# Router logits with the tokens' rows as the stationary operand, and five small reorderings, in a one-core encoder layer with a mixture of experts

### Which function is being tuned?

```python
def expert_choice_moe(xn, router, w_gate, w_up, w_down):
    cap = CAPACITY_FACTOR * s // N_EXPERTS            # 2 * 2048 // 16 = 256
    probs = jax.nn.softmax((xn @ router), axis=-1)    # router: 1024 x 16
    aff, idx = lax.top_k(jnp.swapaxes(probs, 1, 2), cap)
    xe = xn[bidx, idx]
    hid = jax.nn.silu(xe @ w_gate) * (xe @ w_up)      # per expert, 1024 x 1024 each
    ye = (hid @ w_down) * aff[..., None]
    return jnp.zeros_like(xn).at[bidx, idx].add(ye)

def reference(x, mem, ...):
    h = x
    h = h + short_conv_mixer(rms_norm(h, norm_mix[0]), conv_w_in[0], conv_w[0], conv_w_out[0])
    h = h + memory_cross_attention(rms_norm(h, norm_xattn[0]), rms_norm(mem, norm_mem[0]), w_q, w_kv, w_o)
    h = h + expert_choice_moe(rms_norm(h, norm_ffn[0]), router, w_gate, w_up, w_down)
    return rms_norm(h, norm_final)
```

### What was edited?

Six edits, all in one kernel:

1. The router: the tile's rows (128 x 128 blocks of `q_hi` and `q_lo`) are stationary, and 32 or 16 columns of the router stream, into one bank that a product with zeros has opened. The logits come out with tokens on partitions; VectorE adds the halves. The copy to SBUF and the four turning products are gone. VectorE reads the logits ahead of the row statistics in all tiles but the last.
2. The last expert's down product goes to the first group of PSUM banks and no longer waits for the last read of the second group.
3. The gains and taps are copied from PSUM by ScalarE in place of VectorE.
4. 24 products of ones in place of 40 ahead of the first expert.
5. One late piece ahead of the first round in place of three, and one in each of the 15 rounds.
6. At the end GpSimd waits for the scatter of the next-to-last rows only ahead of the next scatter, behind the statistics of the last rows.

```diff
-                dve.wait_ge(rows_turned, 1)
-                dve.tensor_copy(gains..., const_columns[:, 0:4 * KB])...
-                dve.tensor_copy(taps..., const_columns[:, 4 * KB:CONST_ROWS])...
-                dve.wait_ge(columns_read, 2)
...
+                act.wait_ge(rows_turned, 1)
+                act.activation(gains..., const_columns[:, 0:4 * KB], ACT.Copy)...
+                act.activation(taps..., const_columns[:, 4 * KB:CONST_ROWS], ACT.Copy)...
                 strips.split_hi(act, 0, 0)
...
                     def read_logits():
-                        dve.wait_ge(logits_turned, i + 1)
+                        dve.wait_ge(routed, i + 1)
                         dve.wait_ge(r_free, i + 1)
-                        dve.tensor_tensor(rt, bank(1, 0)[:, 0:TB * E]..., rstd3..., ALU.mult)...
+                        dve.tensor_copy(rt, logits_bank(last)[:, :, E:2 * E]).then_inc(halves_added, 1)
+                        dve.wait_ge(halves_added, 2 * i + 1)
+                        dve.tensor_tensor(rt, logits_bank(last)[:, :, 0:E], rt, ALU.add).then_inc(halves_added, 1)
+                        dve.wait_ge(halves_added, 2 * i + 2)
+                        dve.tensor_tensor(rt, rt, rstd3..., ALU.mult)...
...
                         add_half(1 - n, 1)
+                        read_logits()
                         rms(chain, i * 16 + 24, i * 2 + 3, rstd)
-                        read_logits()
...
                     pe.wait_ge(added, i * 8 + 2)
-                    turn_rows(n, 0, 0)
+                    turn_rows(n, 0, 0, lambda k: pe.wait_ge(logits_read, i + 1) if k == 2 else None)
                     pe.wait_ge(added, i * 8 + 4)
-                    pe.wait_ge(logits_read, i + 1)
                     turn_rows(n, 1, 1)
...
-                        pe.matmul(bank(0, 0)[0:2 * E, :], r_pair[:, k, :], q_hi[:, k, :], start=k == 0, stop=False)
-                        ins = pe.matmul(bank(0, 0)[0:E, :], r_pair[:, k, 0:E], q_lo[:, k, :], start=False,
-                                        stop=k == KB - 1)
+                        if k == 0:
+                            pe.matmul(bank(0, 0 if last else 3)[:, 0:TB * 2 * E], ones_b[:, :], zeros_b,
+                                      start=True, stop=False)
+                        for t in range(TB):
+                            c = slice(t * P, (t + 1) * P)
+                            pe.matmul(logits_bank(last)[:, t, :], q_hi[:, k, c], r_pair[:, k, :], start=False,
+                                      stop=False)
+                            ins = pe.matmul(logits_bank(last)[:, t, 0:E], q_lo[:, k, c], r_pair[:, k, 0:E],
+                                            start=False, stop=k == KB - 1 and t == TB - 1)
                     ins.then_inc(routed, 1)
-                    if not last:
-                        pe.wait_ge(added, i * 8 + 12)
-                    pe.wait_ge(logits_out, i + 1)
-                    for t in range(TB):
-                        ins = pe.matmul(bank(1, 0)[:, t * E:(t + 1) * E], logits_t[:, t * P:(t + 1) * P],
-                                        twice[0:2 * E, :], start=True, stop=True)
-                    ins.then_inc(logits_turned, 1)
...
-                pool.wait_ge(next_left, CB * STEP)
                 for c in range(CB):
                     pool.wait_ge(squares, FT * (PIECES + 1) + 2 * c + 1)
...
+                    if c == 0:
+                        pool.wait_ge(next_left, CB * STEP)
                     rows_to_out(LAST_ROWS, 1, c, last_left)
...
-                for piece in range(3):
-                    late_norm(piece)
+                late_norm(0)
...
-                    if r + 3 < LATE:
-                        late_norm(r + 3)
+                    late_norm(r + 1)
...
-                keep_clock(40)
+                keep_clock(24)
...
-                    pe.wait_ge(gate_read, e * 4 + 4)
+                    if has_next:
+                        pe.wait_ge(gate_read, e * 4 + 4)
+                    else:
+                        pe.wait_ge(gate_read, e * 4 + 3)
+                        pe.wait_ge(freed, e * NF + 6)
...
-                            last = product(pe, bank(1, 2 * half + c), ...)
+                            last = product(pe, bank(1 if has_next else 0, 2 * half + c), ...)
...
-                            if kh == 0 and half == 1:
+                            if kh == 0 and half == 1 and has_next:
                                 pe.wait_ge(freed, e * NF + 7)
```

More of the change, by code:

```diff
@@ L170, in build @@
     r_pair = sb("r_pair", [P, KB, 2 * E], F32R)
-    twice = sb("twice", [P, E])
     probs = sb("probs", [P, SEQ // P * E])
@@ L241, in front @@
         value_v = value_d.rearrange("(k p) n -> p k n", p=P)
+        zeros_b = const_rows[:, 0:P // 2].bitcast(BF16)
         const_columns = bank(1, 3)[:, 256:256 + CONST_ROWS]
@@ L279, in front @@
             sem("turned"), sem("scored"), sem("maxed"), sem("exped"), sem("p_done"))
[L280 to L283, removed]
+        routed, halves_added, logits_read, shifted, r_exp, probs_done = (
+            sem("routed"), sem("halves_added"), sem("logits_read"), sem("shifted"), sem("r_exp"), sem("probs_done"))
         tiles = [b[:, :].rearrange("p (t d) -> p t d", t=TB) for b in (h, vin)]
@@ L300, in front, with logits_bank @@
         BODY_CHAIN = 6 + 6 + 4 + 4 + 5
+        def logits_bank(last):
+            return bank(0, 0 if last else 3)[:, 0:TB * 2 * E].rearrange("p (t e) -> p t e", e=2 * E)
         def scores_bank(half, t):
@@ L464, in _ @@
                 act.activation(root[:, 0:MB], var[:, 0:MB], ACT.Sqrt).then_inc(mem_root, 1)
+                act.wait_ge(rows_turned, 1)
+                act.activation(gains[:, :, :].rearrange("p n k -> p (n k)"), const_columns[:, 0:4 * KB],
+                               ACT.Copy).then_inc(columns_read, 1)
+                act.activation(taps[:, :, :].rearrange("p n k -> p (n k)"), const_columns[:, 4 * KB:CONST_ROWS],
+                               ACT.Copy).then_inc(columns_read, 1)
                 strips.split_hi(act, 0, 0)
@@ L654, in attend_tile @@
                     if not last:
-                        act.wait_ge(routed, i + 1)
-                        act.activation(logits_t, bank(0, 0)[0:2 * E, :], ACT.Copy).then_inc(logits_out, 1)
-                    if not last:
                         turned_hi(i + 1)
@@ L742, in _ @@
                 constants(dve.tensor_tensor(r_pair[:, :, E:2 * E], r_raw[:, :, :], r_pair[:, :, 0:E].bitcast(F32), ALU.subtract))
+                dve.wait_ge(rows_turned, 1)
+                constants(dve.memset(zeros_b, 0.0))
                 dve.wait_ge(consts_made, 6)
-                constants(dve.tensor_reduce(twice[:, :], ident[:, :].rearrange("p (m e) -> p e m", e=E), axis=X,
-                                            op=ALU.add))
                 constants(dve.tensor_reduce(own_digit[:, :], ident[:, :].rearrange("p (m a) -> p a m", a=P // E), axis=X,
@@ L834, in add_half, with rms @@
                                           ALU.add).then_inc(added, 1)
-                def rms(chain, count, number, rstd, meanwhile=None):
+                def rms(chain, count, number, rstd):
                     dve.wait_ge(at_squares, count)
@@ L839, in rms @@
                     dve.tensor_scalar(var, tmp, 1.0 / D, RMS_EPS, ALU.mult, ALU.add).then_inc(at_var, 1)
-                    if meanwhile is not None:
-                        meanwhile()
                     dve.wait_ge(at_root, number)
@@ L873, in read_logits @@
                     def read_logits():
-                        dve.wait_ge(logits_turned, i + 1)
+                        dve.wait_ge(routed, i + 1)
                         dve.wait_ge(r_free, i + 1)
-                        dve.tensor_tensor(rt, bank(1, 0)[:, 0:TB * E].rearrange("p (t e) -> p t e", e=E),
-                                          rstd3.unsqueeze(2).to_broadcast([P, TB, E]), ALU.mult).then_inc(
+                        dve.tensor_copy(rt, logits_bank(last)[:, :, E:2 * E]).then_inc(halves_added, 1)
+                        dve.wait_ge(halves_added, 2 * i + 1)
+                        dve.tensor_tensor(rt, logits_bank(last)[:, :, 0:E], rt, ALU.add).then_inc(halves_added, 1)
+                        dve.wait_ge(halves_added, 2 * i + 2)
+                        dve.tensor_tensor(rt, rt, rstd3.unsqueeze(2).to_broadcast([P, TB, E]), ALU.mult).then_inc(
                                               logits_read, 1)
@@ L962, in attend_tile @@
                     else:
[L963 to L967, removed]
+                        rms(chain, i * 16 + 16, i * 2 + 2, rstd3)
                         read_logits()
@@ L992, in _ @@
                 for k in range(KB):
+                    if k == KB - 1:
+                        pe.wait_ge(columns_read, 2)
                     for t in range(MB):
@@ L1202, in attend_tile @@
                             pe.wait_ge(n3_lo, i * KB + (k + 1))
```

(18 more changed lines are left out.)

### What does the profiler show before the change?

The page is one execution under the profiler, slowest core; times in us unless marked ns, Lnnn a source line. Parts: engine busy times, 40 slices in busy tenths (PEclk is TensorE's granted clock), DMA queues, the critical chain, the costliest instruction groups (busy, mean ns, idle before and its releaser), DMA issues. The chain is left out here.

```text
span 2473.2 us, 29924 instructions
## 1 busy us (share of the span) xinstructions
PE 2398.3 (97%) x12122; PEld 2009.5 (81%) x12123; DVE 1351.6 (55%) x1524; ACT 1025.6 (41%) x1183; POOL 209.1 (8%) x188
## 2 busy tenths in 40 slices
PE   7999999999999999999988999999999999999995
PEld 7888888888778788888855888888888888888884
DVE  5353434444345455445466666666666666666674
ACT  4532222222135344343322455454545445454553
POOL 0000000000000000000001101111111100111223
PEclk9999999999999999999999999999999999999998
DMA  7652433342433336334034566666666666666795
GB/s 274 247 180 92 154 118 136 119 136 89 166 120 111 128 120 221 120 132 139 20 103 145 187 216 211 218 221 218 213 215 217 194 211 214 217 221 220 253 317 197
DMA packets 259970, 434.75 MB, mean 176 GB/s; under 512 B 8648, under 2 KB 139776, under 8 KB 259888
## 3 DMA queue, kind: packets, MB, share of 16 engines
q1 hardware_dynamic: 235392, 345.56, 41.5%
q0 software_dynamic: 23200, 87.41, 11.0%
q10 hardware_dynamic: 1296, 0.62, 0.1%
HBM read 373.65 MB, written 59.90 MB: 175 GB/s over the span
## 5 line engine op out<-in xcount | busy, mean ns | idle before, releaser
L90 DVE TENSOR_TENSOR w_lo<-w_raw,w_hi 128x2048 fp32r<-128x2048 f32 x300 | 687.3, 2292 | 613.3 <-ACT w_hi L85 609.2
L85 ACT ACTIVATE w_hi<-w_raw 128x2048 fp32r<-128x2048 f32 x300 | 574.6, 1915 | 669.9 <-PE ps L202 600.1
L1859 PE MATMUL ps<-act_hi,w_hi 128*128 128x512 f32 x1024 | 363.5, 400 | 2.9 <-DVE act_hi L1682 2.9
L1859 PE MATMUL ps<-act_lo,w_hi 128*128 128x512 f32 x1024 | 362.0, 399 | 0.0
L200 PE MATMUL ps<-w_hi,q_hi 128*128 128x512 f32 x800 | 315.0, 394 | 8.7 <-DVE vin L1697 6.7
L202 PE MATMUL ps<-w_hi,q_lo 128*128 128x512 f32 x800 | 312.4, 390 | 0.0
L201 PE MATMUL ps<-w_lo,q_hi 128*128 128x512 f32 x800 | 312.3, 390 | 0.0
L1860 PE MATMUL ps<-act_hi,w_lo 128*128 128x256 f32 x1024 | 288.2, 281 | 0.0
L1860 PE MATMUL ps<-act_lo,w_lo 128*128 128x256 f32 x1024 | 287.6, 281 | 0.0
L1859 PEld LDWEIGHTS ps<-act_hi,w_hi 128*128 128x128 f32 x1024 | 193.1, 189 | 51.3 <-issue 3.2
L1859 PEld LDWEIGHTS ps<-act_lo,w_hi 128*128 128x128 f32 x1024 | 192.4, 188 | 47.8
(11 more groups left out here) (260 smaller groups left out, 3094.3 us busy)
## 6 DMA issues: line engine op xcount, KB each, us to landing
w_raw<-in_moe_w_gate SPq DMA_DIRECT2D x64, 1024.0 KB, 5.3
w_raw<-in_moe_w_up SPq DMA_DIRECT2D x64, 1024.0 KB, 5.3
w_raw<-in_moe_w_down SPq DMA_DIRECT2D x64, 1024.0 KB, 5.1
w_raw<-in_conv_w_in SPq DMA_DIRECT2D x48, 1024.0 KB, 5.2
w_raw<-in_conv_w_out SPq DMA_DIRECT2D x16, 1024.0 KB, 11.3
w_raw<-query_by_keys SPq DMA_DIRECT2D x16, 1024.0 KB, 6.6
w_raw<-values_by_output SPq DMA_DIRECT2D x16, 1024.0 KB, 8.9
h<-in_x SPq DMA_DIRECT2D x6, 2048.0 KB, 9.3
```

Of the source, the lines that this page charges most:

```text
L85: act.activation(self.hi[split], self.raw[raw], ACT.Copy).then_inc(self.hi_done, 1)
L90: dve.tensor_tensor(self.lo[split], self.raw[raw], self.hi[split].bitcast(F32), ALU.subtract).then_inc(self.lo_vector, 1)
L1859: pe.matmul(o, hi[:, k, c], xt[n][:, k, :], start=k == 0, stop=False)
```

### How long did it take before?

| what | value |
|---|---|
| median of 3 runs | 2473.33 us |
| the profiled execution, its own time | 2474.99 us |
| its span in the trace | 2473.2 us |
| mean granted TensorE clock | 0.99 |
| TensorE busy | 2398.3 us (97%) |
| VectorE busy | 1351.6 us (55%) |
| ScalarE busy | 1025.6 us (41%) |
| first product of the key and value projection starts | 16.73 us |
| three of the sixteen late pieces, ahead of the first round | 1.28 us |
| first product of the first expert starts | 1341.98 us |
| last scatter to the output is issued | 2464.43 us |

### Faster or slower?

Slower: a run takes 0.64% more time than it did.

The changed kernel takes 2489.11 us (median of 4 runs, 2487.79 to 2492.24), the kernel before 2473.5 us beside it. The ratio is 1.0064, with a 95% interval of 1.0052 to 1.0077: slower by about 16 us. That is outside the predicted range.

A forecast was written before the change was run, and what follows sets the result against it. TensorE was taken to bound the tiles, VectorE's chain the stretch between stages, GpSimd the very end. +4.3 + 1.0 - 0.9 - 1.2 - 2.6 = +0.6 us, shaded slightly down to 2473.0 us, range 2467 to 2478.5.

The forecast's parts named there:

- Small products at 0.11 us each: Router: 64 small products, each with a 128-column load, take 7.3 us with opening product and waits; about +0.9 us per tile in three tiles.
- The step that failed: Router: loads of 128 columns follow at about 0.11 us, read from 8 products streaming 16 columns and 32 streaming 128.
- the router's +4.3 us: Router, all tiles: about 0.9 us more in each of three tiles, plus logits about 1.6 us later in the last.
- The last tile: Last router: VectorE made pieces at 0.68 us per block, new products need 0.88; logits come about 1.6 us later.
- -1.2 at the start: Constants, at the start: the first projection starts about 1.2 us earlier.
- +1.0 from the late pieces: Pieces in rounds: two fewer ahead of the first round save 0.8 us, but the late rows' store lands later; net +1.0 us.
- the fewer ones: Ahead of the first expert: 16 fewer products of ones are 3.5 us, but VectorE's strips last until 1338.4; only 0.9 us gained.
- -2.6 at the end: End: statistics of the last rows no longer sit out the 2.62 us wait for the scatter; -2.6 us.
- The late rows' store: Between the stages: issued near 1305.0, it lands near 1314.6, where VectorE wants it at 1312.8.
- The down product in the first bank group: Last expert: its down product starts some 5 us earlier, but VectorE waits for gathered rows and GpSimd; gives nothing.
- 0.06 us per product: Router rival: small products overlap loads better, saving some 9 us, time about 2461 us; faster by over 0.2% had chance 0.19.

### Why was the prediction wrong?

**The main cause.** The kernel got 0.64% slower because TensorE's granted clock fell from 1.00 to 0.50 while the router's 64 small products ran. With the router's edit put alone into the kernel before, the kernel took 2495.81 us beside 2476.86 us, 19.0 us more. With 128 columns streamed in each small product of the changed kernel (and a wider opening product with zeros), and nothing else changed, the clock stayed at 1.00 in all four routers and the kernel took 2477.91 us, a ratio of 1.0004 where the change has 1.0064: the fall costs some 15 us.

**Small products at 0.11 us each: right at full clock.** The forecast took 64 loads of 128 columns at 0.11 us, 7.3 us per router and +0.9 us in each of three tiles. The products did start 0.11 us apart until the clock fell. In the kernel with 128 columns the stretch from the first router product to the next tile's first product took 10.9 us, against 9.7 us in the first tile before. The Trainium skill, "TensorE: Matmul & The Clock Gate", section "LDWEIGHTS (loading the stationary operand)", says that the time of a load goes by its columns, whatever the rows, at columns / 1.2 ns, which gives an estimate of 107 ns for 128. The 0.11 us from one load to the next in the trace agrees.

**The step that failed.** "Loads of 128 columns follow each other at about 0.11 us, whether 16 columns stream (0.96 us for 8) or 128" was carried from a burst of 8 products to a stream of 64. Nothing in the prediction asked whether the clock would outlast that stream. In the first tile it lasted 4.9 us; from then on the products started 0.21 us apart, and the fall outlasted the router: the 32 transposes behind it took 6.59 us where they had taken 3.71. That made 15.5 us from the router's first product to the next tile's in each tile, against a forecast of some 11. So the term of the sum that was mis-sized is the router's +4.3 us, which alone measured +19.0 us. With the clock held the term was near: 4.7 us by the medians, from 2473.21 us with the five other edits alone to 2477.91 us with the wide-streaming router beside them, though the runs of the two kernels spread over 7 and 5 us.

**What the kernel before already lost.** In the other two of these tiles the kernel before took 11.4 us, not 9.7. There its own clock fell for a while behind the wait for the copied logits (0.86 on the mean over 12 us), and its 32 transposes took 5.38 us. So with the clock held the edit gains 0.5 us in each of these two, where the forecast had +0.9 us.

**The last tile: mechanism right, size off by the clock.** Logits later by 1.6 us were forecast. VectorE had them scaled 12.4 us after the first router product, for 6.3 us before, so 6.1 us later. With 128 columns streamed it was 8.3 us, or +2.0 us.

**The five other edits: right in sum, and to the tenth by luck.** -1.2 at the start, +1.0 from the late pieces, -0.9 from the fewer ones and -2.6 at the end make -3.7 us. Alone together they measured -3.7 us by the medians (ratio 0.9987, 0.9978 to 0.9997). But in the trace of that kernel the parts miss both ways. Its first router product comes 1.7 us earlier (1.2 forecast). From the last tile's first router product to the first expert's first product it takes 2.3 us more (0.1 forecast), and from there to the last scatter 3.5 us less (2.6 forecast). One trace each is a rough measure: over that last stretch the kernel with the wide-streaming router, whose program is the same there, takes 3.1 us more than this one.

- The late rows' store landed after VectorE wanted it, as forecast, with a wait of 1.87 us in the changed kernel (1.8 forecast). What was not forecast lies behind it. TensorE waited too, its clock stood at 0.50 for longer, and the 14 products of ones ahead of the token list took 4.23 us where they had taken 3.19; the list was read 16.4 us after the late rows' first use, for 15.1 us before.
- The fewer ones gave 0.2 us, not 0.9: from the read of the token list (1328.70, then 1350.01 us) to the first expert product passed 13.28 us before and 13.08 us after. The gather was what the transposes waited for, 2.03 us, and they then ran at the lower clock, 3.22 us for 1.91. All four kernels with 24 products of ones show 3.0 to 3.4 us there, and both with 40 show 1.91.
- The end gained 2.1 us, not 2.6: from the second scatter of the next-to-last rows to the last scatter passed 10.46 us before and 8.34 us after. The wait of 2.62 us ahead of the statistics is gone, but 2.12 us of waiting for the same scatter stand ahead of the next one, in place of 1.61 us for VectorE.

**The down product in the first bank group.** TensorE's wait of 5.27 us ahead of it is gone, and VectorE still stood waiting for gathered rows (8.89 us), as forecast. That this edit gives nothing is read from traces alone; it was not run by itself, and some 1.4 us of the shorter stretch from the first expert to the last scatter have no cause that a run shows.

**The other side.** The prediction named 0.06 us per product as its strongest rival, faster. The one that came, a halved clock, was not among them, and the chance of slower, 0.14, was too low for it.

### What carries over to other kernels?

A price of a small product read from a short burst holds for a long stream only if the clock does: ahead of turning a wide-streaming product round so that few columns stream, ask how long the stream lasts and what runs behind it, since the work behind it pays too. A busy TensorE is no proof that the clock stays up; read the granted clock by windows. Where the stationary loads set the pace anyway, wider streams cost no time: here 128 columns in place of 32 and 16 kept the 0.11 us per product and brought the kernel from 1.0064 to 1.0004 of the time before. That doesn't make the turned router worth having. The five other edits without it stand at 0.9987.

### What did the runs show of the hardware?

The granted clock halved with no idle time on TensorE. The engine had back-to-back products and loads (2.00 of 2.00 us busy in each window), and the clock fell with 32 and 16 columns streamed per load and not with 128. The Trainium skill, "TensorE: Matmul & The Clock Gate", section "HAM oscillation — how this bites in real kernels", ties a fall to stretches in which the engine waits. Here the clock fell without such a stretch, so for this stream the measurement decides.

128 columns of float32r streamed behind each load at the same 0.11 us as 32 did.
